# Decode attention of a hybrid decoder step: which engine's queue fetches the cached pages

**Profiler page.** How to read it: one execution, slowest core, us unless ns; L and a number is a source line. 1 busy time by engine, 2 the same in 40 slices (tenths; PEclk the granted TensorE clock), 3 DMA queues, 4 the chain that set the end, 5 groups by cost and what they waited for, 6 DMA issues and landing times. The chain is left out here.

```text
span 3594.7 us, 63286 instructions
## 1 busy us (share of the span) xinstructions
PE 3263.0 (91%) x25508; PEld 3022.9 (84%) x25508; DVE 1639.7 (46%) x2809; ACT 930.2 (26%) x1681; POOL 298.8 (8%) x399
## 2 busy tenths in 40 slices
PE   7999999988999778756888788999998999999997
PEld 7999999987999777734867546888888899999997
DVE  4544544546536233345654253222334544544545
ACT  4222212123104111112455334111124322122212
POOL 0000000012002122200000300000003100000003
PEclk8999999998999898976999899999999899999998
DMA  5111111014322100010100673111122211111102
GB/s 180 35 58 47 35 58 47 23 60 130 101 76 63 59 3 3 3 33 19 45 4 1 181 248 125 44 44 44 38 79 82 67 55 47 35 58 47 35 24 95
DMA packets 255633, 218.47 MB, mean 61 GB/s; under 512 B 39858, under 2 KB 233179, under 8 KB 254812
## 3 DMA queue, kind: packets, MB, share of 16 engines
q1 hardware_dynamic: 250588, 196.34, 17.5%
q0 software_dynamic: 3824, 19.47, 1.5%
q10 hardware_dynamic: 1040, 0.00, 0.0%
HBM read 179.81 MB, written 35.96 MB: 60 GB/s over the span
## 5 line engine op out<-in xcount | busy, mean ns | idle before, releaser
L1222 PE MATMUL banks<-XR,wR 128*128 128x344 f32 x6336 | 1004.4, 320 | 12.6 <-DVE XR L1455 7.8
L1222 PEld LDWEIGHTS banks<-XR,wR 128*128 128x128 f32 x6336 | 1000.3, 189 | 13.4 <-issue 10.0
L1222 PE MATMUL banks<-hidR,wR 128*128 128x344 f32 x3168 | 515.4, 323 | 6.5 <-DVE A L1354 6.5
L1222 PEld LDWEIGHTS banks<-hidR,wR 128*128 128x128 f32 x3168 | 505.1, 190 | 11.7 <-DVE A L1354 11.7
L850 PE MATMUL banks<-XR,gateR 128*128 128x344 f32 x2304 | 398.2, 330 | 14.7 <-DVE gateR L2537 7.9
L850 PEld LDWEIGHTS banks<-XR,gateR 128*128 128x128 f32 x2304 | 371.3, 190 | 30.1 <-issue 8.3
L1354 DVE TENSOR_TENSOR A<-A,banks 128x344 f32<-128x344 f32 x528 | 264.4, 511 | 192.4 <-PE banks L1222 191.5
L1307 ACT ACTIVATE sq<-sq 128x344 f32<-128x344 f32 x132 | 65.1, 493 | 1006.0 <-DVE sq L1334 1006.0
L850 PE MATMUL banks<-XR,pR 128*128 128x344 f32 (+1 forms) x1944 | 317.8, 325 | 8.0 <-DVE XR L1455 4.4
L850 PEld LDWEIGHTS banks<-XR,pR 128*128 128x128 f32 (+1 forms) x1944 | 311.8, 191 | 15.0 <-issue 10.8
L1334 DVE TENSOR_TENSOR sq<-banks,shared 128x344 f32<-128x344 f32 x132 | 68.2, 517 | 418.1 <-PE banks L1222 418.1
(11 more groups left out here) (430 smaller groups left out, 3685.6 us busy)
## 6 DMA issues: line engine op xcount, KB each, us to landing
wraw<-in_ffn_down SPq DMA_DIRECT2D x22, 1024.0 KB, 4.9
wraw<-in_ffn_gate SPq DMA_DIRECT2D x43, 512.0 KB, 3.7
wraw<-in_ffn_up SPq DMA_DIRECT2D x43, 512.0 KB, 4.8
praw<-in_w_in SPq DMA_DIRECT2D x26, 512.0 KB, 4.3
C<-in_cache_mla SPq DMA_DIRECT2D x64, 144.0 KB, 2.4
C<-in_cache_mla POOLq DMA_DIRECT2D x64, 144.0 KB, 2.8
B<-h_spill SPq DMA_DIRECT2D x6, 1376.0 KB, 10.7
h_spill<-A SPq DMA_DIRECT2D x6, 1376.0 KB, 6.3
```

The costliest lines, as they stand in the source:

```text
L1222: ins = self.k.nc.tensor.matmul(out, wgt[:, a, cols], x(b)[:, grp(g)], start=first and n == 0, stop=last and n == 2)
```

**Timings so far.**

| | before |
|---|---|
| median of three runs | 3597.94 us |
| profiled execution's own time | 3596.29 us |
| its span | 3594.7 us |
| TensorE busy | 3263.0 us (91%) |
| GpSimd busy | 298.8 us (8%) |
| page fetches, by SyncE / by GpSimd | 64 / 64, 144.0 KB each |
| median from issue to landing | 2.4 us / 2.8 us |
| queue of SyncE's fetches (q1) | 196.34 MB, 17.5% of 16 engines' span |
| queue of GpSimd's fetches (q0) | 19.47 MB, 1.5% |
| `decode_attention` in the trace | about 1983 to 2107 us |

**Task.**

```python
def sample_attend(q_lat, q_pe, c_kv, k_pe, pool, page_table):
    DB, T = q_lat.shape[0], q_lat.shape[1]
    past = pool[page_table].reshape(DB, -1, CACHE_W)      # 8 x 2048 x 288, float32
    p_lat, p_pe = past[..., :KV_LORA], past[..., KV_LORA:]
    s_past = jnp.einsum('bqhl,bkl->bhqk', q_lat, p_lat) + jnp.einsum('bqhr,bkr->bhqk', q_pe, p_pe)
    s_new = jnp.einsum('bqhl,bkl->bhqk', q_lat, c_kv) + jnp.einsum('bqhr,bkr->bhqk', q_pe, k_pe)
    ...
    s = jnp.concatenate([s_past.astype(jnp.float32), s_new], axis=-1) * MLA_SCALE
    prob = jax.nn.softmax(s, axis=-1).astype(c_kv.dtype)
    n_past = p_lat.shape[1]
    return (jnp.einsum('bhqk,bkl->bqhl', prob[..., :n_past], p_lat)
            + jnp.einsum('bhqk,bkl->bqhl', prob[..., n_past:], c_kv))
```

**Patch.** Part 1 of every step is issued by SyncE, right behind part 0. GpSimd keeps its three memsets in this stage. The bytes, the ring, the semaphores and the waits are the same ones.

```diff
@@ decode_attention, block.sync
             sp.dma_start(wuk, ...).then_inc(wuk_landed.sem, 16)
             pages(sp, 0, 0)
+            pages(sp, 0, 1)
             sp.wait_ge(cleared.sem, 3)
             ...
             pages(sp, 1, 0)
+            pages(sp, 1, 1)
             sp.dma_start(wuv, ...).then_inc(wuv_landed.sem, 16)
             for n in range(2, N):
                 pages(sp, n, 0)
+                pages(sp, n, 1)
             for dst, src in k.mem_loads:
                 sp.dma_start(dst, src).then_inc(k.mem_ahead.sem, 16)
@@ decode_attention, block.gpsimd
             nc.gpsimd.memset(total, 1.0).then_inc(cleared.sem, 1)
-            for n in range(N):
-                pages(pool, n, 1)
```

**Effect.** Change in run time: +2.6%.

The kernel after takes 3687.2 us, the median of four runs (3682.17 to 3694.7), against 3595.77 us for the kernel before on the same chip: a ratio of 1.0255, with a 95% interval of 1.0226 to 1.0284. That is 91.4 us more.

What follows compares the result with a forecast made beforehand. The prediction took the decode stage as bound by a sequencer's issuing of page fetches, not bytes; 64 moved fetches at 1.467 us add 93.9 us, with the end nearly unchanged, taking 3598 us to 3692 us, range 3682 to 3705 us.

Steps and rivals of the forecast that it cites:

- each moved fetch costs what SyncE's own did, 64 x 1.467 = 93.9 us: Decode stage: GpSimd's 64 fetches, put on SyncE's sequencer, each add 1.467 us, all on the path, 93.9 us.
- SyncE might be a little quicker with GpSimd's fetches gone: Decode stage: SyncE's pace may quicken; one of two small terms moving the sum by some us either way.
- the ring and TensorE have slack: Decode steps: the eight-slot ring never holds SyncE back; TensorE is busy only 4.9 us a step.
- TensorE was to idle for more than half of each step: Decode steps after the change: TensorE idles more than half of each step, which takes 11.7 us.
- the stage's end stays nearly as it is: Decode stage behind the last fetch: its 17 us should stay nearly unchanged, being already work behind the last pages.
- the clock as something that could stretch it: Decode stage's end: TensorE's granted clock, 0.98, may drop and stretch it; a small term of some us.
- the forecast of 94: Decode stage: the predicted growth from 64 moved fetches at 1.467 us each, 93.9 us.
- SyncE alone might issue at twice the pace, if the two engines' fetches hinder each other: Decode stage rival: 1.467 us is mostly contention; steps stay 5.87 us, kernel 3598 us; chance within 0.3% 0.03.
- What GpSimd gained: Decode stage: GpSimd gains nothing from losing its fetches, because no other work waited for it.

**Why the prediction came out, and where it was off.**

**The main cause.** SyncE's sequencer is a serial resource, and every page fetch holds it for 1.43 us, of which the fetch instruction is only 0.34 us. The change put 128 fetches on it in place of 64. Its chain from the first fetch to the last grew by 89.2 us, and the kernel by 91.4 us (3595.77 to 3687.2). Two runs show that this is work of the sequencer. With the page's number worked out from the loop and not read from the page table, so that other pages of the same size were fetched, a fetch cost 0.817 us and the kernel took 3605.13 us, although the same queue carried as many bytes. With half of each page fetched, the kernel did not get faster but took 3709.17 us: the fetch instruction took 0.509 us in place of 0.343 us, 21 us in 128 fetches.

**That each moved fetch costs what SyncE's own did, 64 x 1.467 = 93.9 us.** Right in mechanism, and 5% too large: a fetch costs 1.430 us after, SyncE's own 64 as well as the 64 moved ones, and the chain grew by 89.2 us. With 32 of the 64 fetches put back on GpSimd the kernel took 3637.83 us, 49.4 us less than with all on SyncE: the cost is one for each fetch. The prediction had said that SyncE might be a little quicker with GpSimd's fetches gone, but that these caused the difference is not shown. A few long fetch instructions make up the whole of it: five of 56 took 0.94 to 1.24 us before, where most take 0.34 us, and one of 112 took 1.58 us after. With needless transposes added, and GpSimd as silent as in the kernel after, there were four of 0.88 to 1.66 us and a pace of 1.445 us. What makes them long wasn't found.

**That the ring and TensorE have slack.** Right. SyncE issues the 112 fetches of 14 steps in one unbroken run, and with needless transposes that added 30 us to TensorE's busy time the kernel took 3689.04 us, the same. One detail missed: TensorE was to idle for more than half of each step, and it idles for 41%. It is busy for 94 us of the 160 us of 14 steps, not for the 68 us of before, since its granted clock fell from 0.98 to 0.78.

**That the stage's end stays nearly as it is.** This step failed, by 4.2 us: 17.0 us became 21.2 us. The prediction named the clock as something that could stretch it, and left it out of the sum. In the decode stage TensorE's weight loads now wait 87.3 us in 16 times for the steps' pages, 5.5 us each, its granted clock moves between its two levels (1.2 and 2.4 GHz; 0.78 of full on average, 0.98 before), and the last work of the stage, which is TensorE's own chain, runs partly at the lower one. From the first transpose of the last pages to the next stage that chain took 15.4 us before and 18.6 us after, and 15.3 us with the page table not read, where the clock was 1.00: 3.2 us are the clock. The other 1.0 us is that the last page landed 3.1 us behind its issue and not 2.2 us, for a reason that stays open. The Trainium skill, "TensorE: Matmul & The Clock Gate", section "HAM oscillation", describes a kernel whose work for each tile is shorter than the wait for the next tile's data and whose clock falls again and again. In this trace the clock falls to 0.78 though a step's work, 6.7 us, is longer than the wait of 5.5 us. The loss matters only behind the last fetch; in the steady steps it is hidden in the wait.

**How the two errors met.** The sum was 4.7 us too large for the fetches and 4.2 us too small for the end. The stage grew by 93.4 us in the profiled execution, and it came so near to the forecast of 94 by luck, because the two cancel. The medians of the whole kernel differ by 91.4 us, and the runs of the kernel after alone lie between 3682 and 3695 us, so the times by themselves could not tell errors of this size.

**That SyncE alone might issue at twice the pace, if the two engines' fetches hinder each other.** It did not happen: with GpSimd silent the time from fetch to fetch went from 1.467 to 1.430 us, and not to half.

**What GpSimd gained.** Nothing, as forecast: no other work of it waited for its fetches, and the program behind the stage took 1487.5 us before and 1486.0 us after. The Trainium skill, "DMA: Bandwidth & Descriptors", section "Issuing engine by pattern", says that fetches issued by the sync engine are generally faster than those of GpSimd. Fetch by fetch the traces agree: the instruction takes 0.34 us on SyncE and 0.54 us on GpSimd, and in the kernel before a page landed 2.4 us after its issue by SyncE and 2.8 us after its issue by GpSimd. The kernel is slower all the same, since both sequencers issued a page every 1.47 us before, at the same time, which is twice the rate of either.

**What to carry to other kernels.**

Count fetches per sequencer, not bytes per queue: where a sequencer issues without a pause and the engine behind it waits, the time is the number of fetches times the distance between two of them, and that distance is mostly what stands around the fetch (here the table's read, the addresses and the loop, 1.09 of 1.43 us). Here a second engine that issued half of them doubled the rate, though each of its fetch instructions was slower. Take such fetches off an engine only if its own time is needed, and take cost out of the issuing loop before moving it.

**What the runs showed of the hardware that I had not expected.**

A fetch of 64 rows (72 KB) held SyncE's sequencer for longer than one of 128 rows (144 KB) of the same 1152 bytes each: 0.509 us against 0.343 us, in 128 fetches each, while both landed in 2.2 us. The cause wasn't looked for.

Reading one number of the page table cost SyncE 0.61 us, worked out from 1.430 - 0.817 us between fetches, though the read instruction is 0.266 us; the register instructions, the bounds check and the gaps that come with it are the rest. The Trainium skill, "DMA: Bandwidth & Descriptors", section "Latency and other measured facts", gives a floor of about 600 ns for such a read; here the instruction alone took less than half of that, 0.266 us, and the read with all that belongs to it 0.61 us.
